# Another order of the four attention groups and of the work around them in a two-layer attention stack on one core

**Profile.** How to read it: one execution, slowest core, us unless ns; L and a number is a source line. 1 busy time by engine, 2 the same in 40 slices (tenths; PEclk the granted TensorE clock), 3 DMA queues, 4 the chain that set the end, 5 groups by cost and what they waited for, 6 DMA issues and landing times.

```text
span 1283.9 us, 16912 instructions
## 1 busy us (share of the span) xinstructions
PE 1254.1 (98%) x6430; PEld 1057.1 (82%) x6430; DVE 820.9 (64%) x983; ACT 663.4 (52%) x981; POOL 194.3 (15%) x162
## 2 busy tenths in 40 slices
PE   8999999999999999999999999999999999999998
PEld 6788888888887878888888899788997777888886
DVE  5898655545669866455457655866695677655444
ACT  5667463444466755434445644644547655634443
POOL 4884100001188620000000000000000003000000
PEclk9999999999999999999999998999999999999999
DMA  7533355556353344555564562343334455455551
GB/s 262 185 100 120 131 210 187 192 194 208 132 197 103 125 151 163 213 178 193 193 211 155 215 211 109 122 144 103 121 112 167 152 188 214 169 178 192 196 200 45
DMA packets 34219, 213.12 MB, mean 166 GB/s; under 512 B 4305, under 2 KB 5585, under 8 KB 11506
## 3 DMA queue, kind: packets, MB, share of 16 engines
q1 hardware_dynamic: 34098, 212.21, 46.9%
q0 software_dynamic: 64, 0.13, 0.0%
HBM read 211.28 MB, written 1.05 MB: 165 GB/s over the span
## 4 chain that ended last, share of the span: by engine, by line
PE 86%; DVE 5%; issue 4%; ACT 2%; DMA 1%; POOL 1%; POOLq 0%; DVEq 0%; ACTq 0%
PE bank L587 24%; PE bank L589 24%; PE bank L588 23%; PE bank L1002 3%; PE bank L694 2%; PE bank L753 2%; DVE wlo L1686 2%; PE bank L841 1%; PE bank L713 1%; ACT whi L1228 1%; DMA raw<-in_w_values 1%; DVE z L2166 1%; PE bank L615 1%; PE bank L678 1%; PE bank L1112 1%
## 5 line engine op out<-in xcount | busy, mean ns | idle before, releaser
L1686 DVE TENSOR_TENSOR wlo<-raw,whi 128x2048 fp32r<-128x2048 f32 (+4 forms) x197 | 442.4, 2250 | 246.8 <-ACT whi L1228 245.7
L1228 ACT ACTIVATE whi<-raw 128x2048 fp32r<-128x2048 f32 (+5 forms) x201 | 369.1, 1842 | 131.7 <-PE bank L589 124.0
L587 PE MATMUL bank<-whi,hT_hi 128*128 128x512 f32 (+4 forms) x1040 | 407.3, 392 | 6.2 <-DVE wlo L1686 3.0
L589 PE MATMUL bank<-whi,hT_lo 128*128 128x512 f32 (+4 forms) x1040 | 398.2, 383 | 0.0
L588 PE MATMUL bank<-wlo,hT_hi 128*128 128x512 f32 (+4 forms) x1040 | 397.8, 382 | 0.0
L587 PEld LDWEIGHTS bank<-whi,hT_hi 128*128 128x128 f32 x1040 | 196.6, 189 | 45.7 <-issue 6.8
L589 PEld LDWEIGHTS bank<-whi,hT_lo 128*128 128x128 f32 x1040 | 196.4, 189 | 36.3
L588 PEld LDWEIGHTS bank<-wlo,hT_hi 128*128 128x128 f32 x1040 | 196.9, 189 | 32.9
L587 PE MATMUL bank<-whi,mixT_hi 128*128 128x512 f32 (+1 forms) x248 | 96.5, 389 | 7.6 <-issue 3.9
L589 PE MATMUL bank<-whi,mixT_lo 128*128 128x512 f32 (+1 forms) x248 | 94.6, 381 | 0.0
L588 PE MATMUL bank<-wlo,mixT_hi 128*128 128x512 f32 (+1 forms) x248 | 94.5, 381 | 0.0
(11 more groups left out here) (284 smaller groups left out, 1509.4 us busy)
## 6 DMA issues: line engine op xcount, KB each, us to landing
raw<-in_ff_loop SPq DMA_DIRECT2D x90, 1024.0 KB, 4.8
raw<-in_w_groups SPq DMA_DIRECT2D x64, 1024.0 KB, 4.8
raw<-in_w_out SPq DMA_DIRECT2D x8, 1024.0 KB, 5.6
raw<-in_ff_first SPq DMA_DIRECT2D x6, 1024.0 KB, 4.8
raw<-in_w_values SPq DMA_DIRECT2D x8, 728.0 KB, 4.2
raw<-in_w_comp SPq DMA_DIRECT2D x4, 1024.0 KB, 6.9
raw<-in_ff_last SPq DMA_DIRECT2D x3, 1024.0 KB, 6.8
raw<-in_w_values SPq DMA_DIRECT2D x4, 736.0 KB, 7.4
```

The source lines that it names most:

```text
L587: eng.matmul(out, lhsT=hi, rhs=wh, start=start, stop=False)
L589: return eng.matmul(out, lhsT=lo, rhs=wh, start=False, stop=stop)
L1228: eng.activation(whi[j][:, 0:n], raw[j][:, 0:n], ACT.Copy).then_inc(hi_ready, 1)
L1686: eng.tensor_tensor(wlo[j][:, 0:n], raw[j][:, 0:n], whi[j][:, 0:n].bitcast(F32), ALU.subtract).then_inc(lo_ready, 1)
```

**Timings so far.**

| what | before |
|---|---|
| time, median of 3 runs | 1286.1 us (1285.88 to 1288.0) |
| profiled execution: its time, its span | 1285.88 us, 1283.9 us |
| TensorE busy | 1254.1 us, 98% of the span |
| VectorE, ScalarE, GpSimd busy | 820.9, 663.4, 194.3 us |
| TensorE busy in 100 to 150 us (end of layer 0's attention) | 47.05 of 50 us, granted clock 0.97 |
| TensorE busy in 450 to 500 us (the same of layer 1) | 47.75 of 50 us, granted clock 0.97 |
| TensorE busy in 200 to 300 us (feed-forward) | 100.00 of 100 us, granted clock 1.00 |
| low part of a weight chunk on VectorE, mean | 2250 ns |

**Computes.**

```python
for l in range(DEPTH):                                   # DEPTH = 2
    h = rms_norm(x, attn_norm_g[l])
    proj = h @ w_in[l]
    (mq, mk, mv, dq, dk, dv, sq, sk, sv, iq, ik, iw) = jnp.split(proj, offsets, axis=-1)
    ...
    moba = moba_attention(qk(mq), qk(mk), mv)            # 4 heads, causal (one block of 256)
    diff = diff_attention(...)                           # 4 heads: (softmax(q1 k1) - lam softmax(q2 k2)) v
    diff = rms_norm(diff, diff_subln_g[l]) * (1.0 - lam_init)
    dsa = dsa_attention(qk(sq), qk(sk), sv, iq, ik, iw)  # 4 heads, the 64 best keys of each query by an index score
    mix = jnp.concatenate([moba, diff, dsa], axis=-1)
    x = x + mix @ w_out[l]
    h2 = rms_norm(x, ffn_norm_g[l])
    x = x + (silu(h2 @ w_gate[l]) * (h2 @ w_up[l])) @ w_down[l]
```

**Patch.** The sparse group becomes the third of the four and the second diff group the last. The value columns, the output rows of the weights and the numbers of the diff groups follow. The calls of TensorE, ScalarE and VectorE for a layer are put in a new order; GpSimd's order and the functions are as they were, and no work is added or removed. Of ScalarE's list only the end is shown.

```diff
@@ -51,8 +51,8 @@
-GROUPS = ((T_MQ, T_MK, 2, 1), (T_DQ, T_DK, 4, 6), (T_DQ + 2, T_DK + 2, 4, 7), (T_SQ, T_SK, 5, 7))
-DIFF_GROUPS = (1, 2)
+GROUPS = ((T_MQ, T_MK, 2, 1), (T_DQ, T_DK, 4, 6), (T_SQ, T_SK, 5, 7), (T_DQ + 2, T_DK + 2, 4, 7))
+DIFF_GROUPS = (1, 3)
@@ -959,22 +959,22 @@
-                row_product(2, 0, 0); row_product(2, 0, 1); row_product(2, 1, 0); turn_heads(0, 0)
-                turn_heads(0, 1); row_product(2, 1, 1); turn_heads(1, 0); row_product(3, 0, 0)
-                index_scores(l, 0); row_product(3, 0, 1); index_scores(l, 1); row_product(3, 1, 0)
-                index_scores(l, 2); index_scores(l, 3); row_product(3, 1, 1); index_scores(l, 4)
-                turn_heads(2, 0); turn_heads(2, 1); index_scores(l, 5); row_product(4, 0, 0)
-                row_product(4, 0, 1); group_scores(0); row_product(4, 1, 0); row_product(4, 1, 1)
-                row_product(5, 0, 0); row_product(5, 0, 1); turn_heads(3, 0); row_product(5, 1, 0)
-                group_turn(0); row_product(5, 1, 1); turn_heads(3, 1); row_product(6, 0, 0); turn_heads(4, 0)
-                turn_heads(4, 1); group_scores(1); group_values(0); row_product(6, 0, 1); row_product(6, 1, 0)
-                row_product(6, 1, 1); group_turn(1); group_values(1); group_scores(2); row_product(7, 0, 0)
-                row_product(7, 0, 1); turn_heads(5, 0); row_product(7, 1, 0); row_product(7, 1, 1)
-                turn_heads(5, 1); group_turn(2); mix_turn(0, 0); group_scores(3); mix_turn(0, 1)
-                out_product(0, 0, 0); group_values(2); group_turn(3); out_product(0, 0, 1); group_values(3)
-                out_product(1, 0, 0); mix_turn(1, 0); mix_turn(1, 1); out_product(1, 0, 1); out_product(0, 1, 0)
-                out_product(0, 1, 1); out_product(1, 1, 0); turn_part(l * 3 + 2, 0, 0)
-                turn_part(l * 3 + 2, 0, 1); out_product(1, 1, 1)
+                row_product(2, 0, 0); row_product(2, 0, 1); turn_heads(0, 0); turn_heads(0, 1)
+                row_product(2, 1, 0); turn_heads(1, 0); row_product(2, 1, 1); index_scores(l, 0)
+                index_scores(l, 1); row_product(3, 0, 0); row_product(3, 0, 1); row_product(3, 1, 0)
+                row_product(3, 1, 1); row_product(4, 0, 0); index_scores(l, 2); index_scores(l, 3)
+                index_scores(l, 4); turn_heads(2, 0); index_scores(l, 5); turn_heads(2, 1); row_product(4, 0, 1)
+                group_scores(0); row_product(4, 1, 0); row_product(4, 1, 1); row_product(5, 0, 0)
+                row_product(5, 0, 1); row_product(5, 1, 0); turn_heads(3, 0); group_turn(0); turn_heads(3, 1)
+                row_product(5, 1, 1); group_values(0); turn_heads(4, 0); turn_heads(4, 1); row_product(6, 0, 0)
+                group_scores(1); row_product(6, 0, 1); row_product(6, 1, 0); row_product(6, 1, 1)
+                row_product(7, 0, 0); group_turn(1); turn_heads(5, 0); turn_heads(5, 1); row_product(7, 0, 1)
+                group_scores(2); row_product(7, 1, 0); row_product(7, 1, 1); group_values(1); group_turn(2)
+                group_scores(3); group_values(2); mix_turn(0, 0); mix_turn(0, 1); group_turn(3)
+                out_product(0, 0, 0); group_values(3); out_product(0, 0, 1); out_product(1, 0, 0)
+                mix_turn(1, 0); mix_turn(1, 1); out_product(1, 0, 1); out_product(0, 1, 0); out_product(0, 1, 1)
+                out_product(1, 1, 0); turn_part(l * 3 + 2, 0, 0); turn_part(l * 3 + 2, 0, 1)
+                out_product(1, 1, 1)
@@ -1400,26 +1400,24 @@
...
-                heads_copy(l, 4, 1); square_heads(l, 3, 1); hi(7, 0); attend_exp(A + 1, 1); hi(7, 1)
-                scale_heads(l, 3); copy_z(l, 6, 0); copy_z(l, 6, 1); blend_copy(A + 1); split_hi(t0, 17)
-                diff_stats(l, 1); attend_exp(A + 2, 0); heads_copy(l, 5, 0); copy_z(l, 7, 0); split_hi(t0, 18)
-                heads_copy(l, 5, 1); blend_copy(A + 2); copy_z(l, 7, 1)
-                turned_hi_copy(l * 3 + 1, mixT, halves=(0,), rows=(0,)); split_hi(t0, 19)
-                turned_hi_copy(l * 3 + 1, mixT, halves=(0,), rows=(1,)); attend_exp(A + 3, 1, in_bank=False)
-                diff_stats(l, 2); attend_copy(A + 3, 0); attend_copy(A + 3, 1); split_hi(t0, 20)
-                turned_hi_copy(l * 3 + 1, mixT, halves=(1,)); split_hi(t0, FFN1); split_hi(t0, FFN1 + 1)
-                turned_hi_copy(l * 3 + 2, hT, halves=(0,))
...
+                attend_copy(A + 0, 0); square_heads(l, 3, 0); attend_copy(A + 0, 1); heads_copy(l, 3, 1)
+                hi(7, 0); copy_z(l, 5, 1); square_heads(l, 3, 1); heads_copy(l, 4, 0); heads_copy(l, 4, 1)
+                scale_heads(l, 3); attend_exp(A + 1, 1); copy_z(l, 6, 0); copy_z(l, 6, 1); hi(7, 1)
+                split_hi(t0, 17); heads_copy(l, 5, 0); blend_copy(A + 1); heads_copy(l, 5, 1); split_hi(t0, 18)
+                attend_exp(A + 2, 0, in_bank=False); copy_z(l, 7, 0); split_hi(t0, 19); attend_copy(A + 2, 0)
+                attend_copy(A + 2, 1); diff_stats(l, 1); copy_z(l, 7, 1); attend_exp(A + 3, 1)
+                turned_hi_copy(l * 3 + 1, mixT, halves=(0,)); blend_copy(A + 3); diff_stats(l, 3)
+                split_hi(t0, 20); turned_hi_copy(l * 3 + 1, mixT, halves=(1,)); split_hi(t0, FFN1)
+                split_hi(t0, FFN1 + 1); turned_hi_copy(l * 3 + 2, hT, halves=(0,))
@@ -2028,22 +2026,19 @@
-                lo(1, 0); lo(1, 1); lambda_sums(l); lo(2, 0); lo(2, 1); lambda_value(l); lo(3, 0); index_key(l)
-                head_sums(l, 0, 0); lo(3, 1); head_sums(l, 0, 1); index_sum(l, 0); lo(4, 0); index_sum(l, 1)
-                lo(4, 1); head_sums(l, 1, 0); index_sum(l, 2); index_sum(l, 3); head_sums(l, 1, 1)
-                index_sum(l, 4); index_sum(l, 5); topk_rounds(0, 2); lo(5, 0); attend_mask(A + 0, causal, (0,))
-                head_sums(l, 2, 0); lo(5, 1); attend_mask(A + 0, causal, (1,)); head_sums(l, 2, 1)
-                topk_rounds(2, 3); attend_mask(A + 0, causal, (2,)); topk_rounds(3, 5); attend_copy(A + 0)
-                lo(6, 0); topk_rounds(5, 6); lo(6, 1); head_sums(l, 3, 0); topk_rounds(6, 7); head_sums(l, 3, 1)
-                attend_mask(A + 1, causal); attend_out(A + 0, 0, take(0)); blend(A + 1, 1); lo(7, 0)
-                blend_copy(A + 1); lo(7, 1); split_lo(t0, 17); attend_mask(A + 2, causal); diff_norm(l, 1)
-                mixed(1); blend(A + 2, 0); topk_rounds(7, 8); blend_copy(A + 2); topk_mask()
-                turned_lo_copy(l * 3 + 1, mixT, halves=(0,), rows=(0,)); attend_mask(A + 3, chosen)
-                turned_lo_copy(l * 3 + 1, mixT, halves=(0,), rows=(1,)); attend_copy(A + 3); diff_norm(l, 2)
-                lo_from_pool(2 * l + 1); split_lo(t0, 19); attend_out(A + 3, 1, take(3)); mixed(3)
-                turned_lo_copy(l * 3 + 1, mixT, halves=(1,)); lo_from_pool(2 * l + 2); split_lo(t0, FFN1)
-                add_out(0, 0); add_out(0, 1); add_out(1, 0); turned_lo_copy(l * 3 + 2, hT, halves=(0,))
-                add_out(1, 1); split_lo(t0, FFN1 + 1)
+                lo(1, 0); lo(1, 1); lambda_sums(l); lo(2, 0); lo(2, 1); lambda_value(l); index_key(l); lo(3, 0)
+                lo(3, 1); head_sums(l, 0, 0); lo(4, 0); index_sum(l, 0); index_sum(l, 1); head_sums(l, 0, 1)
+                lo(4, 1); head_sums(l, 1, 0); lo(5, 0); index_sum(l, 2); index_sum(l, 3); index_sum(l, 4)
+                index_sum(l, 5); head_sums(l, 1, 1); topk_rounds(0, 1); lo(5, 1); topk_rounds(1, 3)
+                head_sums(l, 2, 0); attend_mask(A + 0, causal); head_sums(l, 2, 1); lo(6, 0); topk_rounds(3, 4)
+                lo(6, 1); attend_copy(A + 0); topk_rounds(4, 8); topk_mask(); attend_out(A + 0, 0, take(0))
+                head_sums(l, 3, 0); head_sums(l, 3, 1); attend_mask(A + 1, causal); lo(7, 0); blend(A + 1, 1)
+                lo(7, 1); blend_copy(A + 1); split_lo(t0, 17); attend_mask(A + 2, chosen); attend_copy(A + 2)
+                lo_from_pool(2 * l + 1); split_lo(t0, 19); diff_norm(l, 1); mixed(1); attend_mask(A + 3, causal)
+                attend_out(A + 2, 0, take(2)); blend(A + 3, 1); turned_lo_copy(l * 3 + 1, mixT, halves=(0,))
+                blend_copy(A + 3); diff_norm(l, 3); mixed(3); turned_lo_copy(l * 3 + 1, mixT, halves=(1,))
+                lo_from_pool(2 * l + 2); split_lo(t0, FFN1); add_out(0, 0); add_out(0, 1)
+                split_lo(t0, FFN1 + 1); turned_lo_copy(l * 3 + 2, hT, halves=(0,)); add_out(1, 0); add_out(1, 1)
@@ -2514,14 +2509,14 @@
-    values = np.concatenate([ik, iw, mv, dv[:, :, :SEQ], dv[:, :, SEQ:], sv], 2)
+    values = np.concatenate([ik, iw, mv, dv[:, :, :SEQ], sv, dv[:, :, SEQ:]], 2)
-    t["w1_out"] = np.stack([halves(g) for g in np.concatenate([m_rows, d0_rows, d1_rows, s_rows], 1)])
+    t["w1_out"] = np.stack([halves(g) for g in np.concatenate([m_rows, d0_rows, s_rows, d1_rows], 1)])

```

More of the change, by code:

```diff
@@ L1402, in _ @@
                 eng.wait_ge(rs_ready, 2 * l + 1)
[L1403 to L1412, removed]
@@ L1413, in _ @@
-                attend_copy(A + 0, 0); attend_copy(A + 0, 1); heads_copy(l, 3, 1); heads_copy(l, 4, 0)
```

(21 more changed lines are left out.)

**Forecast.** TensorE was taken to bound the kernel, busy for 98% of the span. Against about 6 us lost before stood 8 to 9, so 2 to 3 us more in each layer: 1286.1 + 5 = 1291 us, range 1281 to 1298 us.

**Outcome.** New time over old: 1.0106, so slower.

The kernel after takes 1300.15 us (median of 4 runs, 1299.77 to 1301.81) against 1286.7 us before: a ratio of 1.0106 with a 95% interval of 1.0089 to 1.0124. It is slower by 13.5 us, outside the predicted range of 1281 to 1298 us. The execution behind the profile took 1302.03 us.

What follows compares the result with a forecast made beforehand.

Steps and rivals of the forecast that it cites:

- an order of calls can only change its idle time and its clock in the attention: Attention of two layers: TensorE, busy 98% of the span, idles there; about 6 us a layer is the most to win.
- the 1.95 us wait at the end: TensorE's wait before the first output product, behind VectorE's sparse mask; a slow clock after it costs about 2 us more.
- a diff group as the last brings a longer one: End of each layer's attention: 8 to 9 us lost against about 6 before, so 2 to 3 us more a layer.
- not 4 to 5: Between the last group's scores and its blended turn: TensorE idle for an estimated 4 to 5 us.
- too small a fall of the clock: After the idle time behind the last group's scores: the clock falls as after the gap before, another 2 us.
- Index heads turned earlier: Index heads in the new order: turned earlier, they may wait 1 us for GpSimd.
- Nothing else in the front part of a layer: Up to the first group's scores: the prediction named no loss there beyond the index heads' possible 1 us wait.
- Topk rounds drawn forward: Second group's blend: topk rounds drawn forward delay it by up to 2 us.

**Why the prediction named the right side and missed the size.**

The change made the kernel slower by 13.5 us (1300.15 against 1286.7 us); 1291 us was predicted, with a range up to 1298.

**Main cause.** The new lists of ScalarE and VectorE bring the norm of the MoBA heads about 8 us later. It begins at 55.16 us of layer 0 instead of 47.44, since on ScalarE it stands behind a weight chunk's high part, which waits for TensorE to free a buffer, and on VectorE its sum stands behind the index sums. GpSimd waits 7.47 us for it (7.58 in layer 1), and TensorE 3.11 us for the heads, in each of the two layers; and the granted clock falls, to 0.76 in 61 to 75 us. With only these two calls moved ahead the kernel took 1292.59 us, the wait was gone in both layers, and the stretch from the third projection product to the first group's scores went from 44.1 and 43.0 us to 36.9 and 36.9. With only the new calls up to these scores in the kernel before, and the old order of groups, it took 1296.8 us. The Trainium skill ("TensorE: Matmul & The Clock Gate", section "Architectural detail: the array is 16× 32×32, not 1× 128×128") calls the queues of ScalarE and VectorE strict FIFO; the trace agrees: ScalarE's norm began at 55.16 us, right behind the chunk that ScalarE had waited 3.19 us to begin.

Step by step:

- *TensorE bounds the kernel, and an order of calls can only change its idle time and its clock in the attention.* Right. Of 16.3 us between the spans of the two profiled executions 15.7 lie in the attention of the two layers.
- *Moving the sparse group forward removes the 1.95 us wait at the end, and a diff group as the last brings a longer one: net 2 to 3 us a layer.* Right in sum, and in place: from the last group's scores to the last eight transposes of the output rows each layer takes 40.8 us instead of 38.2, and from the first group's scores to the last's 49.3 instead of 49.5. The parts were different. Between the last scores and the blended transposes TensorE idled only 0.89 + 0.84 = 1.7 us, not 4 to 5; but it ran part of that stretch at the low clock (0.80 in 120 to 145 us, against 0.93 before), and its own work takes longer there and fills part of the wait. With the old calls restored up to the first group's scores it idled 3.4 us between the same two points, and they lay 9.4 us apart instead of 9.6. Too much idle time and too small a fall of the clock were forecast, and the two offset each other: the size of this step is in part luck.
- *Index heads turned earlier may wait 1 us for GpSimd.* They did in layer 0 (0.86 us) and not in layer 1.
- *Nothing else in the front part of a layer, up to the first group's scores.* This is the step that failed: the prediction put the MoBA heads at nothing, without a reason. It asked whether TensorE's calls had moved ahead of GpSimd's finished heads, and not whether what GpSimd itself waits for had moved back. The MoBA heads cost 3.11 us of idle time, and the four calls behind it, at the low clock, 7.97 us instead of the 4.99 us that they take with the norm moved ahead: 3.0 us more. About 1.2 us of these came back, most of it as matmuls of one kind now stand together (with the norm moved ahead those of the index scores took 4.6 us instead of 5.4); 6.0 us in layer 0 and 4.9 us in layer 1 were left. These 10.9 us are two thirds of the 16.3 us. With the old calls restored up to the first group's scores, and so without them, the kernel took 1294.2 us: still slower than before, and inside the range.
- *Topk rounds drawn forward delay the second group's blend by up to 2 us.* In the kernel after TensorE comes to that blend late itself and does not wait. With the norm moved ahead a wait of 1.4 us at that blend shows in each layer, but by its times the topk rounds are the smaller part of it: VectorE came to the group's mask 1.1 us later behind the start of its scores than before, and the blend itself took 3.66 us instead of 1.53, beside GpSimd's preparation of the sparse heads. So removing the main cause won 7.6 us and not the 12 that the first trace suggested: the layers behind the first group's scores gave 2.6 us back.

With the norm moved ahead 6.6 us of loss remain, 7.0 between the profiled spans. By place they are 1.4 and 2.4 us a layer from the last group's scores on, 1.8 and 1.7 between the first group's scores and these, and 2.1 in the opening, less 1.2 us won in each front part. What stays open is how much of this the diff group as the last, the topk rounds drawn forward and the lengthened blend each account for. They were not tried apart.

**What to carry to other kernels.**

An in-order list of calls is judged at the engine that feeds the one that feeds the bottleneck: ask for every small call what now stands ahead of it, and above all whether that waits for a buffer which the bottleneck frees. Here two calls of 0.5 and 0.7 us in the wrong place account for about half of a 13.5 us loss: with them moved ahead 6.6 us were left. And gains and losses of a reordered schedule do not add: the old calls up to the first group's scores with the new ones behind them lost 8.2 us, the new ones with the old ones behind them 10.8, both together 13.5.

**What the runs showed of the hardware that was not expected.**

- A short idle time of TensorE can cost its length twice: 3.11 us without work were followed by 3.0 us lost at the low clock, a matmul step of 0.43 instead of 0.23 us. The fall isn't certain: in one and the same run, with the norm earlier on ScalarE alone, a gap of 2.29 us in layer 0 was followed by the low clock (0.76 in the stretch around it), and one of 2.19 us in layer 1 was not (1.00).
- Steps of GpSimd and VectorE that overlap can lengthen each other, and either may be the one that loses. One step of GpSimd took 2.64 us while VectorE formed a low part from two SBUF tensors, and 1.04 us in the kernel before, with VectorE mostly idle. Around the same step for the other half of the rows (1.10 us) it was VectorE that lost, with index sums that read two SBUF tensors as well: five of them took 5.41 us, and two later ones, with GpSimd mostly idle, 1.01 us. The Trainium skill ("SBUF — State Buffer", section "Who interferes with whom") says that a VectorE instruction with two SBUF inputs contends with a GpSimd instruction that reads SBUF; these durations agree with it. By itself the lengthening of GpSimd's steps did not make TensorE wait for the MoBA heads: with the norm moved ahead such steps remained (2.98 us for a pair that takes 0.87 alone), and TensorE waited for none of them. But it did lengthen the second group's blend on VectorE (3.66 us against 1.53), for which TensorE then waited 1.4 us.
- The 1.95 us gap that the change took away stood behind a step of the sparse mask that took 3.71 us in the kernel before, beside a GpSimd step of 4.53 us; the same step takes 0.66 us in the kernel after:

```profile
120.19 3.71 DVE L1804 TENSOR_SCALAR index<-index 128x384 f32<-128x384 f32 x1
```
